# Two pairs of accumulator banks for the gated heads, index weights projected by rows, and three output units placed beside the last attention pair

**Trace summary.** How to read it: one execution, slowest core, us unless ns; L and a number is a source line. 1 busy time by engine, 2 the same in 40 slices (tenths; PEclk the granted TensorE clock), 3 DMA queues, 4 the chain that set the end, 5 groups by cost and what they waited for, 6 DMA issues and landing times.

```text
span 3186.9 us, 34025 instructions
## 1 busy us (share of the span) xinstructions
PE 2958.1 (93%) x13944; PEld 2373.3 (74%) x13944; DVE 1308.5 (41%) x2066; ACT 1081.7 (34%) x1621; POOL 1242.5 (39%) x1036
## 2 busy tenths in 40 slices
PE   7999988988898999999998999999989888899998
PEld 5888755677776888778876888877766656688886
DVE  3321154453444231065504443244424766456631
ACT  4222344621134222233314332233424334344431
POOL 5454532331014544545452233333443312255553
PEclk9999999989999999999998999999998989899999
DMA  3222211210002222322221113131221101122222
GB/s 136 102 93 87 92 54 47 76 40 1 1 21 73 93 93 89 110 80 93 101 92 47 60 60 107 60 107 61 96 83 50 63 32 42 40 95 103 93 91 81
DMA packets 39755, 234.43 MB, mean 74 GB/s; under 512 B 4264, under 2 KB 4392, under 8 KB 19120
## 3 DMA queue, kind: packets, MB, share of 16 engines
q1 hardware_dynamic: 37104, 224.66, 20.4%
q10 hardware_dynamic: 2496, 7.59, 0.8%
HBM read 227.96 MB, written 4.28 MB: 73 GB/s over the span
## 4 chain that ended last, share of the span: by engine, by line
PE 85%; DVE 8%; ACT 4%; POOL 2%; issue 1%; DMA 0%; SPq 0%; ACTq 0%; POOLq 0%; DVEq 0%
PE bank L355 83%; PE bank L373 2%; POOL slot_lo L341 1%; DVE x L589 1%; ACT slot_hi L329 1%; DVE h_lo L575 1%; POOL acc L1923 0%; DVE y L587 0%; ACT vT L868 0%; DVE S L2880 0%; DVE thr L2700 0%; DVE S L2883 0%; DVE st L1061 0%; DMA slot<-in_wstream 0%; ACT L522 0%
## 5 line engine op out<-in xcount | busy, mean ns | idle before, releaser
L341 POOL TENSOR_TENSOR slot_lo<-slot,slot_hi 128x512 fp32r<-128x512 f32 (+2 forms) x964 | 1149.5, 1224 | 1706.3 <-ACT slot_hi L329 1706.3
L355 PE MATMUL bank<-h_hi,slot_hi 128*128 128x512 f32 x1536 | 633.6, 413 | 57.8 <-DVE h_lo L575 33.7
L355 PE MATMUL bank<-h_lo,slot_hi 128*128 128x512 f32 x1536 | 612.3, 399 | 0.0
L355 PE MATMUL bank<-h_hi,slot_lo 128*128 128x512 f32 x1536 | 612.2, 399 | 0.0
L329 ACT CAST slot_hi<-slot 128x1024 fp32r<-128x1024 f32 (+2 forms) x482 | 426.5, 934 | 538.2 <-PE bank L355 531.5
L355 PEld LDWEIGHTS bank<-h_hi,slot_hi 128*128 128x128 f32 x1536 | 296.3, 193 | 144.1 <-issue 53.8
L355 PE MATMUL bank<-xs_hi,slot_hi 128*128 128x512 f32 x896 | 367.9, 411 | 12.6 <-DVE xs_lo L575 12.4
L355 PE MATMUL bank<-xs_hi,slot_lo 128*128 128x512 f32 x896 | 352.6, 394 | 0.0
L355 PE MATMUL bank<-xs_lo,slot_hi 128*128 128x512 f32 x896 | 351.4, 392 | 0.0
L355 PEld LDWEIGHTS bank<-h_hi,slot_lo 128*128 128x128 f32 x1536 | 296.3, 193 | 65.3
L355 PEld LDWEIGHTS bank<-h_lo,slot_hi 128*128 128x128 f32 x1536 | 296.5, 193 | 62.8 <-issue 4.8
(11 more groups left out here) (428 smaller groups left out, 3700.4 us busy)
## 6 DMA issues: line engine op xcount, KB each, us to landing
slot<-in_wstream SPq DMA_DIRECT2D x159, 1024.0 KB, 4.8
slot<-in_wstream SPq DMA_DIRECT2D x48, 704.0 KB, 3.9
slot<-in_wstream SPq DMA_DIRECT2D x33, 512.0 KB, 3.3
group_natural<-O ACTq DMA_DIRECT2D x1, 2112.0 KB, 13.6
O<-group_natural ACTq DMA_DIRECT2D x4, 528.0 KB, 10.3
x<-in_x SPq DMA_DIRECT2D x2, 1024.0 KB, 10.4
skew<-bias_by_distance ACTq DMA_DIRECT2D x1, 2048.0 KB, 10.7
out_x<-x SPq DMA_DIRECT2D x2, 1024.0 KB, 4.4
```

Of the source, the lines that this page charges most:

```text
L341: ins = pool.tensor_tensor(self.slot_lo[n % 2][:, piece], self.slot[n % 2][:, piece], self.slot_hi[n % 2][:, piece].bitcast(F32), ALU.subt ...
L355: return self.pe.matmul(out, w, rhs, start=start, stop=stop, skip_group_check=True)
```

**Old kernel.**

- median of three runs: 3185.14 us
- profiled execution, its own time: 3188.25 us
- span of its profile: 3186.9 us
- PE busy: 2958.1 us (93%)
- DVE busy: 1308.5 us (41%)
- ACT busy: 1081.7 us (34%)
- POOL busy: 1242.5 us (39%)
- share of PE in the chain that ended last: 85%

**Task.**

```python
def third_block(x, ...):
    h = rms_norm(x, norm_mix[l])
    z = h @ w_in[l]
    (m_q, m_k, m_v, m_o, m_i, m_f, a_q, a_k, a_v, i_q, i_k, i_w) = split_cols(z, IN_SIZES)
    qk = jax.nn.silu(causal_dwconv(jnp.concatenate([m_q, m_k], axis=-1), mlstm_conv_w[l], mlstm_conv_b[l]))
    m_q, m_k = qk[..., :M_HEADS * M_DQK], qk[..., M_HEADS * M_DQK:]
    hm = mlstm_chunkwise(...)          # gated heads: weighted scores, numerator / max(|denominator|, threshold)
    hm = rms_norm(hm, mlstm_norm[l].reshape(M_HEADS, M_DV)).astype(x.dtype)
    hm = jax.nn.sigmoid(m_o) * hm.reshape(bsz, s, M_WIDTH)
    ha = dsa_attention(..., rms_norm(i_k, idx_k_norm[l]), i_w * (IDX_HEADS ** -0.5), rel_bias)
    x = x + jnp.concatenate([hm, ha], axis=-1) @ w_out[l]
    ...

def dsa_attention(q_att, k_att, v_att, q_idx, k_idx, w_idx, rel_bias):
    ...
        isc = jnp.einsum('bqhd,bsd->bqhs', qi, k_idx).astype(jnp.float32) * (IDX_DIM ** -0.5)
        score = jnp.einsum('bqhs,bqh->bqs', jax.nn.relu(isc), wi.astype(jnp.float32))
        _, idx = lax.top_k(score, topk)
    ...
```

**Change tried.** The first opening of a gated head, and the transposes that give its bias columns, move ahead of the last turn of the values. Odd heads use banks 1 and 2 and even heads banks 4 and 5, with two buffers each for `mub` and `thr`; the next head is opened on PE in the third step of the head in front, its first scores come in the fourth, and the norm and root of a head come inside the next one. The four Silu of `qk` become one. The index weights are projected into 8 rows of 512 columns and turned afterwards by four small matmuls. The scores of the index wait for each `qi` and not for the last. The first attention pair's keys and values go through bank 3. Seven of the eight blocks of output units 0, 1 and 2 are issued beside the last pair, and `pe_out3` adds the eighth; the output units rotate over four banks. ACT casts one weight slot earlier.

```diff
--- before.py
+++ after.py
@@ -35,6 +35,7 @@
 SHIFTED = (12, 13, 14, 4, 5, 6, 7, 0, 1, 2, 3, 8, 9, 10, 11)
 
 OUT_BANK = (2, 3, 4, 5, 0, 1, 4, 5)
+OUT3_BANK = (0, 2, 1, 3)
 TAKEN = -3e38
 
...
+                l3["iwt"] = l3["nmu"][0:8, :]
                 with ExitStack() as st2:
                     l3.update(new(st2, raw=[2, T + 3], vT=[2, T]))
...
                     self.ml = ml = new(st2, pick=[4 * P], mub=[T], md=[TT, P], thr=[T], E=[2, T], hm=[T], rstd=[T])
+                    ml["mub"], ml["thr"] = (ml["mub"][:], ds["q"][:, 1, :]), (ml["thr"][:], ds["k"][:, 1, :])
                 with ExitStack() as st2:
                     ds.update(new(st2, S=[2, T], E=[2, T], PT=[2, T], st=[2, 4], o=[2, P]))
...
@@ -851,7 +854,9 @@
         pe.wait_ge(*s["moved"](tag, "v", u))
         if u > 0:
             pe.wait_ge(*s["copied"](tag, "v", u - 1))
-        self.transposes(self.bank[1], vT).then_inc(*s["turned"].mark(tag, "v", u))
+        elif banks[1] == banks[0]:
+            pe.wait_ge(*s["copied"](tag, "k", 0))
+        self.transposes(self.bank[banks[1]], vT).then_inc(*s["turned"].mark(tag, "v", u))
...
@@ -2298,10 +2302,8 @@
                 ins = self.project_slot(self.bank[0][:], hi, lo, k, 1, h, k, k == 0, k == KT - 1)
                 if k == KT - 1:
                     ins.then_inc(*s["projected"].mark("kx"))
-                for c in range(TT):
-                    rows = lambda part: [h[part][:, k, c * P:(c + 1) * P]]
-                    ins = self.project(self.bank[6][:, 8 * c:8 * c + 8], rows(0), rows(1), [hi[:, KT + k, 0:8]], [lo[:, KT + k, 0:8]],
-                                       k == 0 and c == 0, k == KT - 1)
+                ins = self.project(self.bank[6][0:8, :], [hi[:, KT + k, 0:8]], [lo[:, KT + k, 0:8]], [h[0][:, k, :]], [h[1][:, k, :]],
+                                   k == 0, k == KT - 1)
                 if k == KT - 1:
                     ins.then_inc(*s["projected"].mark("iw", also=("slot", n)))
             if k == KT:
@@ -2317,6 +2319,10 @@
             query(2, slot, k)
         pe.wait_ge(*s["rooted"]("m3pre"))
         self.transposes(self.bank[7], self.l3["rstd"]).then_inc(*s["turned"].mark("rstd3"))
+        pe.wait_ge(*s["moved"]("iw"))
+        for c in range(TT):
+            ins = self.mm(self.bank[6][:, 8 * c:8 * c + 8], self.l3["iwt"][:, c * P:(c + 1) * P], self.c("ident", 0, 8)[0:8, :])
+        ins.then_inc(*s["turned"].mark("iw"))
...
@@ -2332,6 +2338,8 @@
         self.act_bias(range(4, 8))
         self.act_slot()
         self.act_gathered_root("m3pre", self.l3["pre"], 1.0 / D, 1e-6)
+        act.wait_ge(*s["projected"]("iw"))
+        act.copy(self.l3["iwt"], self.bank[6][0:8, :]).then_inc(*s["moved"].mark("iw"))
         act.wait_ge(*s["dve_step"]("kx bare"))
...
@@ -2367,11 +2375,12 @@
 
     def pe_select(self):
         pe, s, b = self.pe, self.s, self.se
-        pe.wait_ge(*s["moved"]("qi", 3))
         pe.wait_ge(*s["dve_step"]("kx"))
         for i, (n, hd) in enumerate(self.select_heads()):
             W, e = (n + 1) * P, hd % 2
             hp = slice(e * HD, e * HD + HD)
+            if n == 1 and e == 0:
+                pe.wait_ge(*s["moved"]("qi", hd // 2))
             if i >= 2:
...
@@ -2454,10 +2463,6 @@
     def act_mlstm_qk(self):
         act, s, b = self.act, self.s, self.l3
 
-        def silu(u):
-            act.wait_ge(*s["added"]("mq", u))
-            act.activation(b["qk"][:, u, :], b["qk"][:, u, :], ACT.Silu).then_inc(*s["act_step"].mark("mq", u))
-
         for u in range(4):
             if u == 2:
                 self.act_slot()
@@ -2466,10 +2471,7 @@
             act.wait_ge(*s["scaled"]("mq", u))
             act.activation(b["qk"][:, u, :], b["raw"][:, u % 2, 0:T], ACT.Identity, bias=self.col("mlstm_conv_b_3", u),
                            scale=self.col("mlstm_conv_w_3", u)).then_inc(*s["moved"].mark("mq", u))
-            if u:
-                silu(u - 1)
             yield
-        silu(3)
 
...
@@ -2517,10 +2519,13 @@
             self.project_slot(self.bank[5 * j][:], hi, lo, KT * j, KT, h).then_inc(*s["projected"].mark("mv", u, also=("slot", n) if j else None))
             if u:
                 turn(u - 1)
+        pe.wait_ge(*s["dve_step"]("arg"))
+        self.transposes(self.bank[7], b["cs"]).then_inc(*s["turned"].mark("ct"))
+        self.pe_head_opening(0)
         turn(3)
 
     def act_mlstm_values(self):
-        act, s, b, tmp = self.act, self.s, self.l3, self.ml["mub"][0:4]
+        act, s, b, tmp = self.act, self.s, self.l3, self.ml["mub"][0][0:4]
 
...
@@ -2529,6 +2534,8 @@
             act.copy(b["vT"][:, u % 2, :], self.bank[5 * (u % 2)][:]).then_inc(*s["moved"].mark("mv", u))
 
         self.act_slot()
+        act.wait_ge(*s["added"]("mq", 3))
+        act.activation(b["qk"][:], b["qk"][:], ACT.Silu).then_inc(*s["act_step"].mark("mq"))
         act.wait_ge(*s["added"]("i", len(self.select_heads()) - 1))
...
@@ -2579,129 +2586,179 @@
         for u in range(4):
             for _ in range(3):
                 next(rounds)
+            if u == 0:
+                dve.memset(self.ds["V"][:], 1.0).then_inc(*step.mark())
+                dve.wait_ge(*step.latest())
+            if u == 3:
+                dve.wait_ge(*s["turned"]("ct"))
+                dve.tensor_copy(b["ct"][:], self.bank[7].rearrange("p (n c) -> p n c", c=P)[:, :, 0:4]).then_inc(*s["copied"].mark("ct"))
             dve.wait_ge(*s["turned"]("mv", u))
             dve.tensor_tensor(b["MV"][:, :, u * P:(u + 1) * P], self.bank[2].rearrange("p (k c) -> p k c", c=P),
                               b["rt"][:].unsqueeze(2).broadcast_to([P, TT, P]), ALU.mult).then_inc(*s["copied"].mark("mv", u))
 
 
 
+    def head_banks(self, hd):
+
+        return (self.bank[1], self.bank[2]) if hd % 2 else (self.bank[4], self.bank[5])
+
+    def pe_head_opening(self, hd):
+        pe, s, b, pick = self.pe, self.s, self.l3, self.ml["pick"][:, hd * P:(hd + 1) * P]
+        if hd == 0:
+            pe.wait_ge(*s["pick_in"]())
+            pe.wait_ge(*s["moved"]("mv", 3))
+        elif hd == 1:
+            pe.wait_ge(*s["copied"]("mv", 3))
+        else:
+            pe.wait_ge(*s["rooted"]("m", hd - 2))
+        num, den = self.head_banks(hd)
+        self.mm(num[:], pick, b["nmu"][:]).then_inc(*s["product"].mark("mub", hd))
+        self.mm(den[:], pick, b["arg"][:]).then_inc(*s["product"].mark("thr", hd))
+
     def pe_mlstm_heads(self):
+
         pe, s, b, c = self.pe, self.s, self.l3, self.ml
...
 
         def norm(hd):
             pe.wait_ge(*s["squared"]("m", hd))
...
+            self.mm(self.head_banks(hd)[1][:], self.c("ones"), c["thr"][hd % 2]).then_inc(*s["summed"].mark("m", hd))
+
+        def scores(hd, j):
+            hp = slice(hd % 2 * HD, hd % 2 * HD + HD)
+            self.mm(self.bank[6 + j % 2][:, 0:T - j * P], b["qk"][hp, 2 + hd // 2, j * P:(j + 1) * P], b["qk"][hp, hd // 2, j * P:T]).then_inc(
+                *s["scored"].mark("m", hd, j))
+
+        pe.wait_ge(*s["act_step"]("mq"))
+        scores(0, 0)
+        pe.wait_ge(*s["copied"]("ct"))
         for hd in range(4):
...
+            num, den = self.head_banks(hd)
             for j in range(TT):
                 W, sc = T - j * P, c["E"][:, j % 2, :]
                 if j + 1 < TT:
...
+                    scores(hd, j + 1)
+                elif hd < 3:
+                    scores(hd + 1, 0)
+                yield 1 if j else 4
                 if j == 0:
                     pe.wait_ge(*s["act_step"]("thr", hd))
+                    if hd == 0:
+                        pe.wait_ge(*s["copied"]("mv", 3))
+                if j == 2 and hd < 3:
+                    self.pe_head_opening(hd + 1)
                 pe.wait_ge(*s["multiplied"]("m", hd, j))
...
+                self.mm(num[:, j * P:T], b["MV"][:, j, hd * P:(hd + 1) * P], sc[:, 0:W], j == 0, j == TT - 1)
+                self.mm(den[:, j * P:T], self.c("ones"), sc[:, 0:W], j == 0, j == TT - 1).then_inc(*s["mixed"].mark("m", hd, j))
+                if hd and j == 0:
+                    norm(hd - 1)
         norm(3)
 
     def act_mlstm_heads(self):
         act, s, b, c = self.act, self.s, self.l3, self.ml
 
+        def opening(hd):
+            num, den = self.head_banks(hd)
+            act.wait_ge(*s["product"]("mub", hd))
+            act.copy(c["mub"][hd % 2], num[:]).then_inc(*s["moved"].mark("mub", hd))
+            act.wait_ge(*s["product"]("thr", hd))
+            act.activation(c["thr"][hd % 2], den[:], ACT.Exp).then_inc(*s["act_step"].mark("thr", hd))
+
+        def exps(hd, j):
+            W, E, bias = T - j * P, c["E"][:, j % 2, :], b["ct"][:, j, hd:hd + 1]
+            if j == 0:
+                act.wait_ge(*s["dve_step"]("md", hd))
+            if j >= 2:
+                act.wait_ge(*s["mixed"]("m", hd, j - 2))
+            elif hd:
+                act.wait_ge(*s["mixed"]("m", hd - 1, j + 2))
+            ins = act.activation(E[:, 0:P], c["md"][:, j, :], ACT.Exp, bias=bias)
+            if W > P:
```

(174 more changed lines are left out.)

64 lines of the change are left out of this document (4 added, 60 removed).

**Effect.** Faster: a run takes 1.0% less time than it did.

The changed kernel takes 3149.69 us (median of four runs, 3148.58 to 3158.13) against 3183.65 us for the kernel before on the same chip (3180.43 to 3185.49). The ratio is 0.9898 with a 95% interval of 0.9886 to 0.9911: faster by 28 to 36 us.

What follows compares the result with a forecast made beforehand. The prediction took PE to bound the kernel, losing time idle and at half clock; 13 + 14 + 3 + 2 = 32 us off 3185 us gives 3153 us, and it forecast 3154 us, between 3141 and 3169 us.

Steps and rivals of the forecast that it cites:

- The last pair: End of the kernel: 63 matmuls moved beside the last attention pair take 14.9 us off the end, net 13 us.
- the last part of the mix: Behind the last attention pair: its copy and subtraction meet PE with little left to do, costing about 2 us, a guess.
- The index weights: Inputs of the index: 96 small matmuls at 0.11 us (10.6 us) become 24 wide ones (5.7 us), gain 3 us.
- the prediction's premise: In the touched stretch PE sits idle, and its clock falls to half after idling; PE work filling those gaps counts.
- wait for the last query: Inputs of the index: 2 us of PE's 2.6 us wait for the last query is gained.
- The gated heads: Heads: 8.8 us of waits for the division go, a higher clock gives 5 us; with the first opening, 14 us.
- the first opening: Start of the gated heads: moved forward, it is counted within the 14 us for the heads, without its own size.
- The way to a slower kernel that the prediction named: Heads and last pair: ACT and DVE order puts early work ahead of PE's needs, 3195 us; chance of slower 0.03.

**Why the prediction was right, and where its sum was not.**

**The main cause.** PE sat idle or ran at the half clock in three places, and the change shortened each. With both traces cut at the same events, the changed kernel is 13.0 us shorter around the last attention pair and the output projection, 11.3 us shorter in the inputs of the index, and 7.9 us shorter from the first copy of the values to the end of the gated heads (6.4 us up to the first exponentials, 1.5 us behind them). Smaller differences, -1.5 us and +0.9 us, bring that to 32.7 us, and the medians differ by 34.0 us. The first two places were undone one at a time: without the output units beside the last pair the kernel loses 13.9 us of the profiled span (3168.1 us), and with the index weights by columns again it loses 7.0 us (3156.2 us). All differences of the profiled span are counted from the same early event, the first matmul on the table `skew`, since the start of that matmul scatters by 6 us between runs.

**The last pair: predicted 13 us, measured 13.0 us in the stretch and 13.9 us when undone.** The reasoning was that 63 matmuls of 0.236 us (14.9 us) come off the end, that the pair stays as long because the full clock pays for them, and that the last part of the mix, no longer hidden, costs 2 us. The mechanism is in the traces, but the exact total is partly luck. The pair did not stay as long: it went from 31.3 to 28.7 us, its clock from 0.50 (2745 to 2766 us before) to 1.00. That is 2.6 us that the sum did not have. And from the pair's last transpose to the last matmul of the stretch it went from 43.3 to 33.0 us, so 10.3 us came off the end and not 12.9.

What the clock and the moved work give is told apart by a run that did the moved work beside the pair, threw it away and did it all again behind. It took 8.9 us more than the changed kernel, and 5.0 us less than the kernel with nothing beside the pair (32.2 us for the pair, 1.0 us of which that variant has over the kernel before). Hence of the 13.9 us, 5.0 us come with the full clock (4.0 us if the pair is compared with the one of the kernel before) and 8.9 us with the moved work. That is less than 14.9 us because the changed kernel pays three things which the run with the useless work does not: 1.7 us of waiting for the last part of the mix, 1.5 us for the next weight slot, and a slow start of the units behind. From 2741 to 2744 us nine of their matmuls take 3.6 us and not 2.1; that is 1.6 us, an estimate from their start times. The last 1.2 us stay open.

The Trainium skill, in "TensorE: Matmul & The Clock Gate", section "Part 4: PE-mode transpose", says that transposes in TensorE's transpose mode do not count as busy the way matmuls do. The bare pair is mostly transposes and matmuls of 65 columns, with waits between them, and its clock of 0.50 fits, but no run here separates the transposes from the rest.

**The index weights: predicted 3 us, measured 7.0 us.** The mis-sized term is the price of a small matmul. The prediction took the distance at the full clock, 0.11 us, for all 96 of them. It had read it at 2410 us, where the clock had just come back: the first 72 stood 0.21 us apart, at the half clock, and so did the wide matmuls between them (0.43 us apart at 2408 us, where 0.23 us is the pace at the full clock). In the kernel before PE was busy for all of 2390 to 2410 us, with this clock (the column before the last two):

```profile
2390.00:2400.00 10.00, 10.00 (x39) 9.13 (x40) 9.15 (x9) 8.90 (x15) 6.86 (x5) 0.50 0.23 91
2400.00:2410.00 10.00, 10.00 (x37) 8.94 (x36) 1.43 (x2) 3.04 (x6) 0.22 (x1) 0.50 0.00 0
```

In both kernels the clock was at 0.50 by 2385 us, behind waits of PE (4.7 us for DVE in the kernel before). With the small matmuls it then stayed there, although PE was busy without a gap from 2390 us on. So a low clock is not always what other engines cost PE, and the prediction's premise, that the clock falls after PE has been idle, does not cover this part. A run that issued the 96 of them in one block shows the same: PE was at 1.00 when the block began, stayed busy without a gap, and was at 0.50 after some 40 of them, and that kernel took 3178.5 us (6.8 us of it a wait for a weight slot that only this layout has). In the changed kernel, with the index weights as 24 matmuls of 512 columns, the clock was back at 1.00 by 2390 us, although PE had more idle time than before. The Trainium skill, in the same page, section "What's actually happening", says that the gate is set by how busy PE has been recently. If busy is read as the profile's busy share, the trace disagrees: the share was 100% over 2400 to 2410 us and the clock was half.

The rest of the 11.3 us in this stretch is the 2.6 us wait for the last query, foreseen as 2 us, which no run isolated, and 1.5 us ahead of the first projection. These also appear with the weights by columns. In that place the kernel before shows a clock of 0.86 (2370 to 2380 us) and the run with the weights by columns 1.00; why they differ there stays open.

**The gated heads: predicted 14 us, measured 7.9 us, and for another reason.** This step failed. The prediction said that with a second pair of banks the 8.8 us of waits for the division go, and that the clock, 0.86 in part of the heads, rises, which it counted as 5 us. The waits at the opening did go, but the heads proper, from the first exponentials to the sigmoid, went only from 107.5 to 106.0 us, and the clock did not rise: its mean over that stretch is 0.90 before and 0.90 after. PE's idle time in it went up, from 16.4 us (91.1 us busy) to 19.0 us (87.0 us busy). In the changed kernel the division of a head, 5.5 us with its long reciprocal, two rounds of the top k and the scaling of an output gate stand in DVE's order ahead of the next head's first multiplication, so PE waits as before, under another name. DVE's timeline after, and the PE matmul that waited:

```profile
2522.16 0.69 DVE L2729 SCALAR_TENSOR_TENSOR thr<-bank,thr 128x512 f32<-128x512 f32 x1 [2.24 <-PE bank L356]
2522.88 0.69 DVE L2731 TENSOR_TENSOR thr<-bank,thr 128x512 f32<-128x512 f32 x1
2523.61 3.35 DVE L2733 RECIPROCAL thr<-thr 128x512 f32<-128x512 f32 x1
2527.00 0.69 DVE L2735 TENSOR_TENSOR hm<-bank,thr 128x512 f32<-128x512 f32 x1
2527.72 0.56 DVE L2432 MAX8 top<-sel 128x8 f32<-128x384 f32 x1
...
2530.11 0.68 DVE L2795 TENSOR_TENSOR og<-bank,rstd 128x512 f32<-128x512 f32 x1
2530.70 1.14 DVE L2724 SCALAR_TENSOR_TENSOR E<-bank,E 128x512 f32<-128x512 f32 x2
...
2531.53 1.10 PE L356 MATMUL bank<-E,MV 128*128 128x512 f32 x2 [2.90 <-DVE E L2724]
```

The multiplication starts at 2530.70 us, and only then can PE go on, at 2531.53 us, after 2.9 us of waiting. With nothing changed but this order, the division behind the next head's first multiplication, the heads take 97.6 us and the profiled span is 8.0 us shorter. The medians, 3147.05 us against 3149.69 us, differ by less, and their intervals overlap. That shows the cause of the stall in the traces; as a gain in time it is not certain. The change did not collect it.

The 6.4 us that the start of the heads did gain had no term of their own. The prediction's 14 us are 8.8 and 5 us, which leaves next to nothing for the first opening, named beside them; and putting that opening back behind the values cost 0.1 us. What counted is that it no longer waits for DVE. It was made to wait again, for the copy of the bias columns out of bank 4, behind the last copy of the values and the memset of V. Then the kernel took 3165.0 us, 10.9 us more of the profiled span than without: 3.1 us of waiting, which came 1 us behind a wait of 2.2 us, and then 10 us at the half clock. Up to the first exponentials it takes 20.0 us again (20.8 before, 14.4 after), so these waits are what the change took out there. In that run the heads proper take 110.6 us, 3.1 us more than before, so nothing shows that the rest of their rearrangement helped; but that run was at the half clock when they began, and the kernel before was at 1.00 two microseconds into them, so the two are not quite alike.

**The sum.** 32 us were predicted, 34.0 us measured. The total was near by luck, because two errors cancelled: 6 us too much in the heads, 6 us too little in the index inputs (11.3 against 3 and 2 us). The single Silu was given no term, and no run undid it; the stretch that holds it is 1.5 us shorter. The four banks of the output units, bank 3 for the first pair and the early cast were not undone alone either.

The way to a slower kernel that the prediction named, orders on ACT and DVE that stall PE longer, was real in the heads, but it only ate the gain there.

**What to carry to other kernels.**

Price a matmul by the clock that the stretch has, not by its pace elsewhere, and read the clock of the rows before trusting a busy share: here 8-column matmuls kept PE 100% busy at half speed. A second buffer lets an engine go on only if the engine that frees it is also given its work in that order, so when a wait is taken away, look at what stands ahead of the next thing in the releasing engine's queue. Work placed in a stretch at the half clock shortened it here, from 31.3 to 28.7 us, so the bare tail of a pipeline is the first place to put some. When a total agrees, check the terms: here one was 6 us too high and another 6 us too low.

**What was not expected of the hardware.**

- PE's clock fell from 1.00 to 0.50 while PE was busy without a gap, in a series of 96 8-column matmuls. Their distance went from 0.11 to 0.21 us.
- 63 useless matmuls of 512 columns beside the last pair made the profiled span 5.0 us shorter than with none (the medians differ by 3.4 us, with intervals that overlap).
- Waits on DVE that held PE for 3.1 us more cost 10.9 us in the profiled span; behind them a busy PE ran at 0.50 for 10 us.
- The start of the same, unchanged code varied by 6 us between profiled runs (2338.7 to 2344.8 us behind the start of the span), as much as some effects under study; cutting the traces at a common event brought repeated stretches within 0.1 us of each other (83.3 to 83.4 us from `skew` to the first score of the index in the changed kernel and the five variants that leave this part as it is).
